# Streaming encoder step on 8 cores: part of a depthwise convolution moved from TensorE to VectorE, and the stages reordered

## Chip, cores and metric

One Trainium2 chip, 8 cores, one launch. The metric is the device time of the slowest core in microseconds (us). Each core runs the same program on its own data: one prompt stream of 8192 frames and four of the 32 running streams (128 sample frames). No data passes between cores.

## What is computed

A one-layer encoder. All of it is matmuls with 1024, 512 or 2816 wide operands, apart from a causal depthwise convolution with 31 taps, two layernorms, three rmsnorms and gates. Cut to what matters:

```python
h = rmsnorm(x, g_mix)
z = h @ w_in + b_in                      # 4096 columns: a_lin, a_gate, u, v (512 each), ga, gb (1024 each)
glu = a_lin * sigmoid(a_gate)
xc = concat([conv_hist, glu], axis=1)    # conv_hist: 30 rows
yc = depthwise_causal(xc, w_dw, b_dw)    # 31 taps, 512 channels
y_a = silu(layernorm(yc)) @ w_a_out + b_a_out
vn = layernorm(v)
y_b = (u * spatial_gating(vn, w_s, b_s)) @ w_b_out     # 128-frame chunks, 4 groups
x = x + (sigmoid(ga) * y_a + sigmoid(gb) * y_b) @ w_o
gu = rmsnorm(x, g_ffn) @ w_ffn_in
x = x + (silu(gu[:, :2816]) * gu[:, 2816:]) @ w_ffn_out
y = rmsnorm(x, g_final)
```

The outputs are y for prompt and sample, the last 30 convolution inputs of both, and vn of the sample streams.

## The kernel before

The work of a core is 17 passes: 16 prompt passes of 512 frames (T = 512, four 128-row tiles, NT = 4), then one sample pass of 128 frames (T = 128, NT = 1). A pass runs 27 weight stages in a fixed order (`build_stage_table`): a_gate, a_lin, u, v, ga0, ga1, gb0, gb1, a_out, b_out, wo0, wo1, fi0 to fi10, then six fo stages. Each stage's weights are up to 1 MB of bf16 in one of four slots of `ring`; `acquire_stage` (L553) names the slot and issues the load of the stage three places ahead. In pass 0 the weights come as f32, are scaled and cast half by half on VectorE (DVE) and ScalarE (ACT) (`produce_stage`, L496 to L541) and written to `wscr` in DRAM by a DMA from GpSimd's queue (L540); later passes load them from `wscr` on SyncE's queue (L550).

`Sched.op` (L56) sets all order. Every operation names the buffers that it reads and writes, and is appended to its engine's list. Each engine works through its list in order; an operation waits on the semaphores of the last writers and readers of its buffers. TensorE (PE) skips waits on itself (L73). DVE and ACT don't: an operation that reads what the one before it on the same engine wrote waits for that one's semaphore. PSUM is eight banks of 128x512 f32, handed out round robin by `next_bank` (L347), so a stage of four chunks takes the banks that were used two such stages ago, and waits until these are read.

Inside a prompt pass the first half is the mix (L621 to L831):

- a_gate and a_lin: 32 matmuls each (L625, L636); ACT applies the sigmoid (L629), DVE multiplies into `gl` (L640), which has 30 columns of history ahead of 512 new ones.
- the convolution (L652 to L667): for each of four channel groups 31 matmuls of 128x512 accumulate in one bank; the weights of tap k are the diagonal matrix `diag[:, k, cc, :]` and the moving operand is `gl` shifted by k. ACT copies the result to `ycsb` (L665), then moves the last 30 columns of `gl` to its front (L670).
- u (L692) and v (L705, L709). DVE takes the statistics of v from PSUM (L712, L714), `ln_finish` (L924) makes scale and bias from them (a square root on ACT, L925, two small DVE operations), ACT normalises into `vhat` (L720), DVE scales into `vg` (L733).
- `ycsb` is transposed on PE (L741), DVE takes its statistics (L744, L746), `ln_finish`, ACT writes `yctm` (L751).
- ga0 and ga1 (L760; sigmoid on ACT, L764), the spatial gating (PE L772; DVE L777 and L780, over `tsg` into `ybin`), the transposes back (L788) with the silu on ACT (L791) into `sa`, then gb0 and gb1 (L800, L804).
- a_out and b_out (L812, L818), merged on DVE into `hT` over `t1` and `t2` (L823, L826, L829), then wo (L842).

The second half is the FFN (fi: L859, L865, L870, L873; fo: L889, L895), the final norm (L906 to L914), the store of y, and the norm and transposes of the next pass (`rms_pre` L565, `rms_T` L578).

In pass 0, between a_lin and the convolution, `setup_late` (L378) loads and prepares constants: among them `wcol` (L404; the taps as a 128x4x32 f32 tile) and `diag`, built by 124 DVE multiplications of the 128x128 identity (L409). All its buffers share one tag, `CL`, so its steps run one after another, and PE's next step waits for the last.

Of the kernel before, what the change touches and what calls it, by code (L numbers as in the profile page):

```python
# [174 lines left out]
def build_program(n_prompt_pass=NPASS_PROMPT, do_sample=True, debug=False):  # L175
# [54 lines left out]
    with es:  # L230
# [358 lines left out]
        def run_pass(kind, p, xb, hook_pre=None, hook_T=None):  # L589
# [31 lines left out]
            slot, W = acquire_stage("a_gate")  # L621
            for n in range(4):
                bk = next_bank()
                for kc in range(8):
                    S.op("pe", lambda e, kc=kc, n=n, bk=bk, W=W: e.matmul(  # L625
                        psf(bk, T), lhsT=W[:, kc, n * 128:(n + 1) * 128], rhs=hT[:, kc, 0:T],
                        start=(kc == 0), stop=(kc == 7)),
                        reads=[RING[slot]] + HTall(kc), writes=[PS[bk]], signal=(kc == 7))
                S.op("act", lambda e, n=n, bk=bk: e.activation(  # L629
                    out=RR[:, 16 + n, 0:T], in_=psf(bk, T), func=AF.Sigmoid, bias=col("b_in", 4 + n)),  # L630
                    reads=[PS[bk], CONST], writes=[R[16 + n]])
            slot, W = acquire_stage("a_lin")
            for n in range(4):
                bk = next_bank()
                for kc in range(8):
                    S.op("pe", lambda e, kc=kc, n=n, bk=bk, W=W: e.matmul(  # L636
                        psf(bk, T), lhsT=W[:, kc, n * 128:(n + 1) * 128], rhs=hT[:, kc, 0:T],
                        start=(kc == 0), stop=(kc == 7)),
                        reads=[RING[slot]] + HTall(kc), writes=[PS[bk]], signal=(kc == 7))
                S.op("dve", lambda e, n=n, bk=bk: e.scalar_tensor_tensor(  # L640
                    out=gl_data(n), in0=v3(psf(bk, T)), scalar=col("b_in", n), in1=v3(RR[:, 16 + n, 0:T]),
                    op0=ALU.add, op1=ALU.mult), reads=[PS[bk], R[16 + n], CONST], writes=[GL[n]])
# [8 lines left out]
            conv_banks = []
            for cc in range(4):  # L652
                bk = next_bank()
                conv_banks.append(bk)
                for k in range(KW):
                    if sample:
                        rhs = gl[:, cc, 0:248].rearrange("p (s r) -> p s r", r=62)[:, :, k:k + 32]
                        out = psf(bk, 128).rearrange("p (s r) -> p s r", r=32)
                    else:
                        rhs = gl[:, cc, k:k + T]  # L660
                        out = psf(bk, T)
                    S.op("pe", lambda e, k=k, cc=cc, rhs=rhs, out=out: e.matmul(  # L662
                        out, lhsT=diag[:, k, cc, :], rhs=rhs, start=(k == 0), stop=(k == KW - 1)),
                        reads=[GL[cc], CL], writes=[PS[bk]], signal=(k == KW - 1))
                S.op("act", lambda e, cc=cc, bk=bk: e.activation(  # L665
                    out=ycsb[:, cc, 0:T], in_=psf(bk, T), func=AF.Identity, bias=col("b_dw", cc)),
                    reads=[PS[bk], CONST], writes=[YC[cc]])  # L667
            if not sample and not last:
                for cc in range(4):
                    S.op("act", lambda e, cc=cc: e.activation(out=gl[:, cc, 0:30], in_=gl[:, cc, T:T + 30],  # L670
                                                             func=AF.Copy), reads=[GL[cc]], writes=[GL[cc]])
            if want_state:
                bk = next_bank()
                for cc in range(4):
                    S.op("pe", lambda e, cc=cc, bk=bk: e.transpose(
                        out=ps[:, bk, cc * 128:(cc + 1) * 128], in_=glf[:, cc, :], identity=ident_f[:]),
                        reads=[GLF, CONST], writes=[PS[bk]], signal=(cc == 3))
                S.op("act", lambda e, bk=bk: e.activation(out=stf[:], in_=psf(bk), func=AF.Copy),
                     reads=[PS[bk]], writes=[STF])
                if sample:  # L680
                    for stq in range(4):
                        S.op("pool", lambda e, stq=stq: e.dma_start(
                            out=scs[30 * stq:30 * stq + 30, :], in_=stf[32 * stq + 2:32 * stq + 32, :]),
                            reads=[STF], dma="misc")
                else:
                    S.op("pool", lambda e: e.dma_start(out=scp[:, :], in_=stf[98:128, :]),
                         reads=[STF], dma="misc")
            slot, W = acquire_stage("u")
            for n in range(4):
                bk = next_bank()  # L690
                for kc in range(8):
                    S.op("pe", lambda e, kc=kc, n=n, bk=bk, W=W: e.matmul(  # L692
                        psf(bk, T), lhsT=W[:, kc, n * 128:(n + 1) * 128], rhs=hT[:, kc, 0:T],
                        start=(kc == 0), stop=(kc == 7)),
                        reads=[RING[slot]] + HTall(kc), writes=[PS[bk]], signal=(kc == 7))
                S.op("act", lambda e, n=n, bk=bk: e.activation(
                    out=usb[:, n, 0:T], in_=psf(bk, T), func=AF.Identity, bias=col("b_in", 8 + n)),
                    reads=[PS[bk], CONST], writes=[U[n]])
# [55 lines left out]
            for hh in range(2):  # L754
                slot, W = acquire_stage("ga%d" % hh)
                for n in range(4):
                    c = hh * 4 + n
                    bk = next_bank()
                    for kc in range(8):
                        S.op("pe", lambda e, kc=kc, n=n, bk=bk, W=W: e.matmul(  # L760
                            psf(bk, T), lhsT=W[:, kc, n * 128:(n + 1) * 128], rhs=hT[:, kc, 0:T],
                            start=(kc == 0), stop=(kc == 7)),
                            reads=[RING[slot]] + HTall(kc), writes=[PS[bk]], signal=(kc == 7))
                    S.op("act", lambda e, c=c, bk=bk: e.activation(  # L764
                        out=RR[:, c, 0:T], in_=psf(bk, T), func=AF.Sigmoid, bias=col("b_in", 16 + c)),
                        reads=[PS[bk], CONST], writes=[R[c]])
# [260 lines left out]
```

How the kernel before makes its waits and increments, by code:

```python
            def body(e, ops=ops):  # L119
                for waits, fn, inc in ops:
                    for sk, v in waits:
                        e.wait_ge(self.sem[sk], v)
                    if fn is None:
                        continue
                    ins = fn(e)
                    if inc is not None:
                        if isinstance(ins, (list, tuple)):
                            for i_ in ins:
                                i_.then_inc(self.sem[inc[0]], inc[1])
                        else:
                            ins.then_inc(self.sem[inc[0]], inc[1])
```

## Time and profile before

| | us |
|---|---|
| median of 2 runs | 4405.34 (4405.3 to 4405.37) |
| the profiled execution | 4408.13 |
| its span, slowest core (4) | 4406.6 |
| spans of the 8 cores | 4383.8 to 4406.6 |
| busy in the span: PE, DVE, ACT, POOL | 3877.9, 1245.8, 1313.5, 68.7 |

Each core's granted TensorE clock is 0.943 to 0.947 of full speed on average. A busy PE is counted from modelled ends, so stage lengths are better read from start to start. The profile has pass 0 from 0 to 569 us, one prompt pass about every 247 us after it, and the sample pass from 4299.6 us to the end.

### The profile page before, as it was taken

To read this page: it belongs to the slowest core of one execution; us is meant where nothing else is said; L and a number is where in the kernel's file an instruction comes from. 1 tells how busy PE (TensorE), PEld (TensorE's weight loads), DVE (VectorE), ACT (ScalarE), POOL (GpSimd) and SP (SyncE) were. 2 spreads that over 40 slices of the span, in tenths; PEclk is the share of its full clock that TensorE was granted. 3 is DMA by queue.
4 is the path that set the end of the run, shared out by engine and by line. 5 is a ranking of instruction groups with operands and counts; after the bars stand their busy time and mean duration, and the time that the engine had idled before them with its cause. 6 is when DMAs were issued, how large, how long until landed. Compare 5 with 4: busy or idle time off the path is not lost.

```text
span 4406.6 us, 52848 instructions; the slowest of 8 cores (4383.8 to 4406.6 us)
## 1 busy us (share of the span) xinstructions
PE 3877.9 (88%) x18971; PEld 1815.6 (41%) x19326; DVE 1245.8 (28%) x2286; ACT 1313.5 (30%) x2114; POOL 68.7 (2%) x125
## 2 busy tenths in 40 slices
PE   2366689999899999999899999999899999999886
PEld 0122234444444444444444444444444444444435
DVE  1332223232323223232323223232323223232322
ACT  2043232232323232232323232232323232232313
POOL 0000000000000000000000000000000000000000
PEclk7687889999999999999999999999999999999998
DMA  6077823434243343434243333434343343334346
GB/s 175 24 221 219 267 107 134 148 125 168 105 158 124 139 143 134 148 126 166 107 161 120 144 139 138 144 133 159 114 159 125 139 143 133 141 134 143 116 160 244
DMA packets 132064, 641.96 MB, mean 146 GB/s; under 512 B 11315, under 2 KB 34427, under 8 KB 73058
## 3 DMA queue, kind: packets, MB, share of 16 engines
q1 hardware_dynamic: 109362, 539.70, 35.5%
q0 software_dynamic: 22448, 98.86, 5.9%
q8 instruction: 161, 2.64, 0.2%
q14 instruction: 93, 0.76, 0.1%
HBM read 573.98 MB, written 64.53 MB: 145 GB/s over the span
## 4 chain that ended last, share of the span: by engine, by line
PE 76%; DMA 7%; DVE 7%; issue 5%; ACT 5%; DVEq 0%; ACTq 0%; SPq 0%; POOL 0%; POOLq 0%
PE ps L859 14%; PE ps L865 13%; PE ps L889 13%; PE ps L662 10%; PE ps L800 5%; PE ps L760 5%; PE ps L842 4%; PE ps L705 2%; PE ps L625 2%; PE ps L636 2%; PE ps L692 2%; DMA xa<-w_ffn_in 2%; DVE t L826 2%; ACT hT L584 1%; ACT junk L566 1%
## 5 line engine op out<-in xcount | busy, mean ns | idle before, releaser
L859 PE MATMUL ps<-hT,ring 128*128 128x512 bf16 (+1 forms) x2928 | 706.9, 384 | 75.5 <-ACT sgt L870 34.7
L865 PE MATMUL ps<-hT,ring 128*128 128x512 bf16 (+1 forms) x2928 | 686.2, 375 | 3.5 <-issue 0.2
L889 PE MATMUL ps<-ring,RR 128*128 128x512 bf16 x2811 | 620.2, 380 | 14.2 <-ACT sgt L870 5.8
L873 DVE TENSOR_TENSOR RR<-ps,sgt 128x512 bf16<-128x512 f32 (+1 forms) x374 | 249.0, 668 | 1043.6 <-PE ps L865 906.6
L870 ACT ACTIVATE sgt<-ps 128x512 bf16<-128x512 f32 (+1 forms) x374 | 214.9, 578 | 913.5 <-PE ps L859 907.3
L859 PEld LDWEIGHTS ps<-hT,ring 128*128 128x128 bf16 x2992 | 293.5, 101 | 422.4 <-issue 110.9
L662 PE MATMUL ps<-gl,diag 128*128 128x512 bf16 (+1 forms) x2075 | 438.8, 370 | 3.0 <-ACT wsTb L449 1.3
L865 PEld LDWEIGHTS ps<-hT,ring 128*128 128x128 bf16 x2992 | 292.6, 100 | 346.1 <-issue 24.5
L889 PEld LDWEIGHTS ps<-ring,RR 128*128 128x128 bf16 x2860 | 279.0, 98 | 348.4 <-issue 17.5
L760 PE MATMUL ps<-hT,ring 128*128 128x512 bf16 (+1 forms) x1057 | 252.0, 400 | 75.0 <-ACT vhat L720 68.2
L662 PEld LDWEIGHTS ps<-gl,diag 128*128 128x128 bf16 x2108 | 200.1, 97 | 239.1 <-issue 3.9
L566 ACT ACTIVATE junk<-xa 128x1024 bf16<-128x1024 f32 x130 | 136.5, 1050 | 425.1 <-DVE xa L846 399.7
L842 PE MATMUL ps<-ring,hT 128*128 128x512 bf16 x1023 | 232.6, 382 | 14.7 <-DVE hT L829 12.6
L800 PE MATMUL ps<-hT,ring 128*128 128x512 bf16 (+1 forms) x1056 | 228.7, 374 | 1.7
L895 DVE TENSOR_TENSOR xa<-ps,xa 128x512 f32<-128x512 f32 x130 | 89.7, 692 | 433.6 <-PE ps L889 433.5
L712 DVE BATCH_NORM_STATS2 st<-ps 128x6 f32<-128x512 f32 x65 | 45.4, 699 | 587.8 <-PE ps L709 586.2
L581 PE MATMUL ps<-ident_b,htm 128*128 128x128 bf16 x1040 | 81.1, 238 | 136.6 <-DVE htm L574 136.2
L760 PEld LDWEIGHTS ps<-hT,ring 128*128 128x128 bf16 x1088 | 109.1, 104 | 212.5 <-issue 115.1
L665 ACT ACTIVATE ycsb<-ps,vcol 128x512 bf16<-128x512 f32 (+1 forms) x68 | 45.5, 669 | 499.2 <-PE ps L662 499.2
L584 ACT ACTIVATE hT<-ps 128x1024 bf16<-128x1024 bf16 x130 | 122.3, 1023 | 208.2 <-PE ps L581 208.2
L842 PEld LDWEIGHTS ps<-ring,hT 128*128 128x128 bf16 x1040 | 101.9, 98 | 142.0 <-issue 26.7
L800 PEld LDWEIGHTS ps<-hT,ring 128*128 128x128 bf16 x1088 | 105.8, 100 | 117.9 <-issue 1.3
(122 smaller groups left out, 3067.0 us busy)
## 6 DMA issues: line engine op xcount, KB each, us to landing
ring<-wscr SPq DMA_DIRECT2D x432, 1024.0 KB, 4.8
xa<-xp POOLq DMA_DIRECT2D x16, 2048.0 KB, 9.7
yp<-xa POOLq DMA_DIRECT2D x64, 512.0 KB, 5.3
wscr<-ring POOLq DMA_DIRECT2D x27, 1024.0 KB, 9.5
ring<-wscr SPq DMA_DIRECT2D x32, 768.0 KB, 4.1
xa<-w_ffn_in SPq DMA_DIRECT2D x44, 512.0 KB, 7.2
xa<-w_in SPq DMA_DIRECT2D x16, 1024.0 KB, 8.5
xa<-w_ffn_out SPq DMA_DIRECT2D x10, 1024.0 KB, 8.1
```

Of the source, the lines that this page charges most:

```text
L566: S.op("act", lambda e: e.activation(out=junk[:], in_=xa[:, xb, i, :], func=AF.Square, accum_out=ss[:, which, i:i + 1]), reads=xall(xb, i) ...
L584: S.op("act", lambda e, bk=bk: e.activation(out=hT[:, :, i * 128:(i + 1) * 128], in_=psb(bk).rearrange("p (k t) -> p k t", t=128), func=AF ...
L662: S.op("pe", lambda e, k=k, cc=cc, rhs=rhs, out=out: e.matmul(out, lhsT=diag[:, k, cc, :], rhs=rhs, start=(k == 0), stop=(k == KW - 1)), r ...
L760: S.op("pe", lambda e, kc=kc, n=n, bk=bk, W=W: e.matmul(psf(bk, T), lhsT=W[:, kc, n * 128:(n + 1) * 128], rhs=hT[:, kc, 0:T], start=(kc == ...
L800: S.op("pe", lambda e, kc=kc, n=n, bk=bk, W=W: e.matmul(psf(bk, T), lhsT=W[:, kc, n * 128:(n + 1) * 128], rhs=hT[:, kc, 0:T], start=(kc == ...
L842: S.op("pe", lambda e, kc=kc, i=i, bk=bk, W=W: e.matmul(psf(bk), lhsT=hT[:, kc, i * 128:(i + 1) * 128], rhs=W[:, kc, :], start=(kc == 0), ...
L859: S.op("pe", lambda e, kc=kc, jj=jj, bk=bkg, W=W: e.matmul(psf(bk, T), lhsT=W[:, kc, jj * 128:(jj + 1) * 128], rhs=hT[:, kc, 0:T], start=( ...
L865: S.op("pe", lambda e, kc=kc, jj=jj, bk=bku, W=W: e.matmul(psf(bk, T), lhsT=W[:, kc, 256 + jj * 128:256 + (jj + 1) * 128], rhs=hT[:, kc, 0:T],
L870: S.op("act", lambda e, bk=bkg, tb=tb: e.activation(out=sgt[:, tb, 0:T], in_=psf(bk, T), func=AF.Silu), reads=[PS[bkg]], writes=[SGT[tb]])
L873: S.op("dve", lambda e, j=j, bk=bku, tb=tb: e.tensor_tensor(out=RR[:, j, 0:T], in0=psf(bk, T), in1=sgt[:, tb, 0:T], op=ALU.mult), reads=[P ...
L889: S.op("pe", lambda e, kk=kk, j=j, i=i, bk=bk, W=W: e.matmul(psf(bk), lhsT=RR[:, j, i * 128:(i + 1) * 128], rhs=W[:, kk, :], start=(j == 0 ...
L895: S.op("dve", lambda e, i=i, h=h, bk=bk: e.tensor_tensor(out=xa[:, xb, i, h * 512:(h + 1) * 512], in0=psf(bk), in1=xa[:, xb, i, h * 512:(h ...
```

## The change

Four things change, all in the mix and in `setup_late`.

1. Of the 31 taps, the first 14 (`NDVE`) are computed on DVE: per channel group one `tensor_scalar` and 13 `scalar_tensor_tensor` over 128x512 (`dve_conv`), accumulating in f32 in `tsg`, the last one written as bf16 to `t1` or `t2`. PE does the other 17 taps, and one more matmul with the identity that adds the DVE sum.
2. The order. DVE gets groups 0 and 1 ahead of u and v, groups 2 and 3 behind v's norm. PE's order becomes a_gate, a_lin, u, v, ga0, ga1, spatial gating, convolution, first chunk of gb0, transposes of `ycsb`, the other three chunks of gb0, two chunks of gb1, transposes back, two chunks of gb1, a_out.
3. `diag` is built by four GpSimd `affine_select` over 128x31x128 in place of the 124 DVE operations.
4. A helper, `fm_stage`, replaces the repeated loop over a stage's chunks; it acquires the stage when it is called, and issues a chunk's 8 matmuls and its evacuation when `ch(n)` is called.

```diff
-            for k in range(KW):
-                for cc in range(4):
-                    S.op("dve", lambda e, k=k, cc=cc: e.tensor_scalar(
-                        out=diag[:, k, cc, :], in0=ident_f[:], scalar1=wcol[:, cc, k:k + 1],
-                        scalar2=None, op0=ALU.mult), reads=CR, writes=C)
+            for cc in range(4):
+                S.op("pool", lambda e, cc=cc: e.affine_select(
+                    out=diag[:, :, cc, :], in_=wcol[:, cc, 0:KW].unsqueeze(2).to_broadcast([128, KW, 128]),
+                    pattern=[[0, KW], [-1, 128]], compare_op=ALU.is_equal, fill=0.0, base=0,
+                    channel_multiplier=1), reads=CR, writes=C)
...
+            NDVE = 14
+            accb = [t1[:, 0, :], t1[:, 1, :], t2[:, 0, :], t2[:, 1, :]]
+            ACCB = [T1[0], T1[1], T2[0], T2[1]]
...
+            def dve_conv(cc):
+                tb = cc % 2
+                acc = v3(tsg[:, tb, 0:T])
+                S.op("dve", lambda e: e.tensor_scalar(out=acc, in0=gl_tap(cc, 0), scalar1=wcol[:, cc, 0:1],
+                                                      scalar2=None, op0=ALU.mult),
+                     reads=[GL[cc], CL], writes=[TSG[tb]])
+                for k in range(1, NDVE):
+                    lastk = k == NDVE - 1
+                    out = v3(accb[cc][:, 0:T]) if lastk else acc
+                    S.op("dve", lambda e, k=k, out=out: e.scalar_tensor_tensor(
+                        out=out, in0=gl_tap(cc, k), scalar=wcol[:, cc, k:k + 1], in1=acc,
+                        op0=ALU.mult, op1=ALU.add),
+                        reads=[GL[cc], CL, TSG[tb]], writes=[ACCB[cc]] if lastk else [TSG[tb]])
+
+            dve_conv(0)
+            dve_conv(1)
...
+            ch = fm_stage("u", ev_u)
+            for n in range(4):
+                ch(n)
+
             slot, W = acquire_stage("v")
...
+            dve_conv(2)
+            dve_conv(3)
+
+            for hh in range(2):
...
+                ch = fm_stage("ga%d" % hh, ev_ga)
...
+            for cc in range(4):
+                bk = next_bank()
+                for k in range(NDVE, KW):
...
+                    S.op("pe", lambda e, k=k, cc=cc, out=out: e.matmul(
+                        out, lhsT=diag[:, k, cc, :], rhs=gl_tap(cc, k), start=(k == NDVE), stop=False),
+                        reads=[GL[cc], CL], writes=[PS[bk]], signal=False)
+                S.op("pe", lambda e, cc=cc, bk=bk: e.matmul(
+                    psf(bk, T), lhsT=ident_b[:], rhs=accb[cc][:, 0:T], start=False, stop=True),
+                    reads=[ACCB[cc], CONST], writes=[PS[bk]], signal=True)
...
+            ch0 = fm_stage("gb0", ev_gb_of(0))
+            ch0(0)
             tbanks = []
             for i in range(NT):
...
+            for n in range(1, 4):
+                ch0(n)
+            ch1 = fm_stage("gb1", ev_gb_of(1))
+            ch1(0)
+            ch1(1)
             for cc in range(4):
...
+            ch1(2)
+            ch1(3)
             slot_a, Wa = acquire_stage("a_out")
```

The operations of v's norm, the spatial gating, the transposes and all that follows a_out are unchanged in themselves.

## Rows read from the trace of the kernel before

**Rows 1.** The page, part 4: the chain that ended last, by engine.
```profile
PE 76%; DMA 7%; DVE 7%; issue 5%; ACT 5%; DVEq 0%; ACTq 0%; SPq 0%; POOL 0%; POOLq 0%
```
**Rows 2.** Windows, three passes: us, busy PE PEld DVE ACT POOL, clock, DMA, GB/s.
```profile
0.00:569.00 569.00, 277.33 (x1183) 123.50 (x1205) 164.26 (x383) 160.53 (x251) 22.01 (x43) 0.77 0.59 183
...
2054.90:2302.80 247.90, 235.08 (x1132) 108.82 (x1153) 70.55 (x122) 75.00 (x120) 2.89 (x5) 0.97 0.38 138
...
4299.60:4406.60 107.00, 71.12 (x827) 57.35 (x827) 24.79 (x75) 31.03 (x71) 3.13 (x6) 0.82 0.70 251
```
**Rows 3.** Timeline of PE, mix of one steady pass (start, length, instruction, [idle before]).
```profile
2068.86 26.98 PE L662 MATMUL ps<-gl,diag 128*128 128x512 bf16 x122
2095.68 7.07 PE L692 MATMUL ps<-hT,ring 128*128 128x512 bf16 x31
...
2111.17 1.07 PE L741 MATMUL ps<-ident_b,ycsb 128*128 128x128 bf16 x16
2116.05 7.98 PE L760 MATMUL ps<-hT,ring 128*128 128x512 bf16 x31 [3.82 <-ACT vhat L720]
2124.28 7.07 PE L760 MATMUL ps<-hT,ring 128*128 128x512 bf16 x31 [0.25 <-ACT yctm L751]
...
2146.78 1.03 PE L812 MATMUL ps<-sa,ring 128*128 128x512 bf16 x4
```
**Rows 4.** Windows: the microsecond behind the wait at L760 (columns as in rows 2).
```profile
2116.00:2117.00 1.00, 0.95 (x3) 0.40 (x3) 0.89 (x2) 0.72 (x2) 0.00 (x0) 0.50 0.00 0
```
**Rows 5.** Groups of DVE by shape (count, busy us, mean ns, idle before).
```profile
L914 DVE SCALAR_TENSOR_TENSOR xa<-xa,rs_,gfb 128x1024 f32<-128x1024 f32 x65 | 83.5, 1284 | 6.8
...
L526 DVE TENSOR_SCALAR ring<-xa,vcol 128x512 bf16<-128x512 f32 x76 | 36.8, 484 | 191.8 <-ACT ring L534 72.9 <-DMA xa<-w_ffn_in 60.8 <-DMA xa<-w_in 58.1
L409 DVE TENSOR_SCALAR diag<-ident_f,wcol 128x128 bf16<-128x128 f32 x124 | 35.5, 286 | 15.4 <-ACT wcol L404 2.0 <-DVE diag L409 0.4
```
**Rows 6.** Timeline of DVE, same pass.
```profile
2118.53 0.69 DVE L744 BATCH_NORM_STATS2 st<-ps 128x6 f32<-128x512 bf16 x1
...
2131.68 0.69 DVE L777 TENSOR_TENSOR tsg<-ps,cst 128x512 f32<-128x512 f32 x1 [8.52 <-PE ps L772]
2132.47 0.69 DVE L780 TENSOR_TENSOR ybin<-tsg,usb 128x512 bf16<-128x512 f32 x1
2133.08 0.68 DVE L777 TENSOR_TENSOR tsg<-ps,cst 128x512 f32<-128x512 f32 x1
...
2150.34 0.74 DVE L823 SCALAR_TENSOR_TENSOR t<-ps,vcol,RR 128x512 bf16<-128x512 f32 x1
2151.00 0.68 DVE L826 TENSOR_TENSOR t<-ps,RR 128x512 bf16<-128x512 f32 x1
```
**Rows 7.** Timeline of ACT, same pass.
```profile
2112.40 1.28 ACT L925 ACT_TABLE_LOAD   x1 [8.88 <-DVE mv L714]
...
2114.65 1.45 ACT L720 ACTIVATE vhat<-ps,lnb,lr 128x512 f32<-128x512 f32 x2 [0.65 <-DVE lnb L930]
...
2122.30 0.30 ACT L925 ACTIVATE lsd<-mv,epst 128x4 f32<-128x4 f32 x1 [4.49 <-DVE mv L746]
2123.25 2.79 ACT L751 ACTIVATE yctm<-ps,lnb,lr 128x512 bf16<-128x512 bf16 x4 [0.65 <-DVE lnb L930]
...
2127.35 4.78 ACT L764 ACTIVATE RR<-ps,vcol 128x512 bf16<-128x512 f32 x8
```
**Rows 8.** Groups of POOL (count, busy us, mean ns, idle before).
```profile
L412 POOL TENSOR_SCALAR_AFFINE_SELECT stf<-stf 128x512 f32<-128x512 f32 x1 | 0.6, 632 | 77.5 <-DVE diag L409 77.5
```
**Rows 9.** Timeline of PE in pass 0, behind the building of `diag`.
```profile
166.33 1.09 PE L417 MATMUL ps<-ident_f,stf 128*128 128x128 f32 x4 [50.44 <-POOL stf L412]
```
**Rows 10.** Timeline of PE in the sample pass.
```profile
4301.49 7.34 PE L662 MATMUL ps<-gl,diag 128*128 128x128 bf16 x124
...
4331.11 0.39 PE L812 MATMUL ps<-sa,ring 128*128 128x128 bf16 x4
...
4339.90 3.13 PE L842 MATMUL ps<-ring,hT 128*128 128x512 bf16 x8 [1.29 <-DMA ring<-wscr]
```

More of the change, by code:

```diff
@@ L619, in v3 @@
                 return ap.rearrange("p (s r) -> p s r", r=32) if sample else ap
[L621 to L629, printed above, removed]
+            NDVE = 14
@@ new lines, in run_pass, with fm_stage, chunk @@
+            accb = [t1[:, 0, :], t1[:, 1, :], t2[:, 0, :], t2[:, 1, :]]
+            ACCB = [T1[0], T1[1], T2[0], T2[1]]
+            def fm_stage(name, evac):
+                slot, W = acquire_stage(name)
+                def chunk(n):
+                    bk = next_bank()
+                    for kc in range(8):
+                        S.op("pe", lambda e, kc=kc, n=n, bk=bk, W=W: e.matmul(
+                            psf(bk, T), lhsT=W[:, kc, n * 128:(n + 1) * 128], rhs=hT[:, kc, 0:T],
+                            start=(kc == 0), stop=(kc == 7)),
+                            reads=[RING[slot]] + HTall(kc), writes=[PS[bk]], signal=(kc == 7))
+                    evac(n, bk)
+                return chunk
@@ L630, in run_pass, with ev_gate @@
+            def ev_gate(n, bk):
+                S.op("act", lambda e: e.activation(
                     out=RR[:, 16 + n, 0:T], in_=psf(bk, T), func=AF.Sigmoid, bias=col("b_in", 4 + n)),
                     reads=[PS[bk], CONST], writes=[R[16 + n]])
-            slot, W = acquire_stage("a_lin")
+            ch = fm_stage("a_gate", ev_gate)
             for n in range(4):
[L634 to L640, printed above, removed]
+                ch(n)
@@ L641, in run_pass, with ev_lin @@
+            def ev_lin(n, bk):
+                S.op("dve", lambda e: e.scalar_tensor_tensor(
                     out=gl_data(n), in0=v3(psf(bk, T)), scalar=col("b_in", n), in1=v3(RR[:, 16 + n, 0:T]),
@@ L650, in run_pass @@
                 setup_late()
[L651 to L679, printed above, removed]
-                if sample:
[L681 to L696, printed above, removed]
+            def gl_tap(cc, k):
+                if sample:
+                    return gl[:, cc, 0:248].rearrange("p (s r) -> p s r", r=62)[:, :, k:k + 32]
+                return gl[:, cc, k:k + T]
@@ L697, in run_pass, with ev_u @@
+            dve_conv(0)
+            dve_conv(1)
+            def ev_u(n, bk):
+                S.op("act", lambda e: e.activation(
                     out=usb[:, n, 0:T], in_=psf(bk, T), func=AF.Identity, bias=col("b_in", 8 + n)),
                     reads=[PS[bk], CONST], writes=[U[n]])
+            ch = fm_stage("u", ev_u)
+            for n in range(4):
+                ch(n)
             slot, W = acquire_stage("v")
@@ L735, in run_pass, with ev_ga @@
                         reads=[VH[vb], CL], writes=[VG[i]])
-            tbanks = []
-            for i in range(NT):
-                bk = next_bank()
-                tbanks.append(bk)
-                for cc in range(4):
-                    S.op("pe", lambda e, cc=cc, i=i, bk=bk: e.transpose(
-                        out=psb(bk)[:, cc * 128:(cc + 1) * 128], in_=ycsb[:, cc, i * 128:(i + 1) * 128],
-                        identity=ident_b[:]), reads=[YC[cc], CONST], writes=[PS[bk]], signal=(cc == 3))
-                S.op("dve", lambda e, i=i, bk=bk: e.bn_stats(out=st6[:, 1, i, :], in_=psb(bk)[:, 0:512]),
-                     reads=[PS[bk]], writes=[ST6[1, i]])
-                S.op("dve", lambda e, i=i: e.bn_aggr(out=mv[:, 1, i, :], in_=st6[:, 1, i, :]),
-                     reads=[ST6[1, i]], writes=[MV[1]])
-            ln_finish(1, NT)
-            for i in range(NT):
-                bk = tbanks[i]
-                S.op("act", lambda e, i=i, bk=bk: e.activation(
-                    out=yctm[:, i, :], in_=psb(bk)[:, 0:512], func=AF.Identity, scale=lr[:, 1, i:i + 1],
-                    bias=lnb[:, 1, i:i + 1]), reads=[PS[bk], LR[1], LNB[1]], writes=[YT[i]])
+            dve_conv(2)
+            dve_conv(3)
             for hh in range(2):
-                slot, W = acquire_stage("ga%d" % hh)
-                for n in range(4):
+                def ev_ga(n, bk, hh=hh):
                     c = hh * 4 + n
[L758 to L764, printed above, removed]
+                    S.op("act", lambda e: e.activation(
                         out=RR[:, c, 0:T], in_=psf(bk, T), func=AF.Sigmoid, bias=col("b_in", 16 + c)),
                         reads=[PS[bk], CONST], writes=[R[c]])
+                ch = fm_stage("ga%d" % hh, ev_ga)
+                for n in range(4):
+                    ch(n)
             wsx = wsTb if sample else wsT
@@ new lines, in run_pass @@
+                S.op("pe", lambda e, cc=cc, bk=bk: e.matmul(
+                    psf(bk, T), lhsT=ident_b[:], rhs=accb[cc][:, 0:T], start=False, stop=True),
+                    reads=[ACCB[cc], CONST], writes=[PS[bk]], signal=True)
+                S.op("act", lambda e, cc=cc, bk=bk: e.activation(
+                    out=ycsb[:, cc, 0:T], in_=psf(bk, T), func=AF.Identity, bias=col("b_dw", cc)),
+                    reads=[PS[bk], CONST], writes=[YC[cc]])
+            if not sample and not last:
+                for cc in range(4):
+                    S.op("act", lambda e, cc=cc: e.activation(out=gl[:, cc, 0:30], in_=gl[:, cc, T:T + 30],
+                                                             func=AF.Copy), reads=[GL[cc]], writes=[GL[cc]])
@@ new lines, in run_pass @@
+            if want_state:
+                bk = next_bank()
+                for cc in range(4):
+                    S.op("pe", lambda e, cc=cc, bk=bk: e.transpose(
+                        out=ps[:, bk, cc * 128:(cc + 1) * 128], in_=glf[:, cc, :], identity=ident_f[:]),
+                        reads=[GLF, CONST], writes=[PS[bk]], signal=(cc == 3))
+                S.op("act", lambda e, bk=bk: e.activation(out=stf[:], in_=psf(bk), func=AF.Copy),
+                     reads=[PS[bk]], writes=[STF])
+                if sample:
+                    for stq in range(4):
+                        S.op("pool", lambda e, stq=stq: e.dma_start(
+                            out=scs[30 * stq:30 * stq + 30, :], in_=stf[32 * stq + 2:32 * stq + 32, :]),
+                            reads=[STF], dma="misc")
+                else:
+                    S.op("pool", lambda e: e.dma_start(out=scp[:, :], in_=stf[98:128, :]),
+                         reads=[STF], dma="misc")
@@ new lines, in ev_gb_of, with ev_gb @@
+            def ev_gb_of(hh):
+                def ev_gb(n, bk):
+                    c = hh * 4 + n
+                    S.op("act", lambda e: e.activation(
+                        out=RR[:, 8 + c, 0:T], in_=psf(bk, T), func=AF.Sigmoid, bias=col("b_in", 24 + c)),
+                        reads=[PS[bk], CONST], writes=[R[8 + c]])
+                return ev_gb
+            ch0 = fm_stage("gb0", ev_gb_of(0))
+            ch0(0)
+            tbanks = []
+            for i in range(NT):
+                bk = next_bank()
+                tbanks.append(bk)
+                for cc in range(4):
+                    S.op("pe", lambda e, cc=cc, i=i, bk=bk: e.transpose(
+                        out=psb(bk)[:, cc * 128:(cc + 1) * 128], in_=ycsb[:, cc, i * 128:(i + 1) * 128],
+                        identity=ident_b[:]), reads=[YC[cc], CONST], writes=[PS[bk]], signal=(cc == 3))
+                S.op("dve", lambda e, i=i, bk=bk: e.bn_stats(out=st6[:, 1, i, :], in_=psb(bk)[:, 0:512]),
+                     reads=[PS[bk]], writes=[ST6[1, i]])
+                S.op("dve", lambda e, i=i: e.bn_aggr(out=mv[:, 1, i, :], in_=st6[:, 1, i, :]),
+                     reads=[ST6[1, i]], writes=[MV[1]])
@@ new lines, in run_pass @@
+            ln_finish(1, NT)
+            for i in range(NT):
+                bk = tbanks[i]
+                S.op("act", lambda e, i=i, bk=bk: e.activation(
+                    out=yctm[:, i, :], in_=psb(bk)[:, 0:512], func=AF.Identity, scale=lr[:, 1, i:i + 1],
+                    bias=lnb[:, 1, i:i + 1]), reads=[PS[bk], LR[1], LNB[1]], writes=[YT[i]])
+            for n in range(1, 4):
[3 more added lines that the diff above has]
+            ch1(1)
@@ L787, in run_pass @@
+            for cc in range(4):
+                bk = next_bank()
                 for i in range(NT):
```

21 lines of the change are left out of this document (7 added, 14 removed).

## The prediction

> **What bounds the kernel now.** Read the chain by engine first [rows 1]: TensorE (PE) holds 76% of it, every other engine and the DMA 7% or less. The windows then say that this isn't one case but three [rows 2]. Pass 0 takes 569 us with PE busy for 277 of them: it is paced by preparing weights. Fifteen prompt passes take about 247 us each, PE busy 235 of 248, DVE only 70.6: here 1 us more or less on PE's path counts 15 times. The sample pass (107 us) has PE at 71 us and the DMA at 70%: weight loads. The timeline of PE then shows the mix of a steady pass [rows 3]. From the end of a_lin (2068.86, my t = 0) to a_out (2146.78) are 77.9 us, in which 124 tap matmuls take 26.8 (0.216 each), so a 32-matmul stage 6.9; u and v together 15.5. There is one real hole: PE waits 3.8 us for `vhat`, since ga0 wants the banks that v still holds. Behind it the granted clock is 0.50 [rows 4], the 1.2 GHz level: the 32 matmuls from about 2115.6 (one record is missing ahead of 2116.05) to 2124.0 take 8.4 in place of 6.9. So that hole costs 3.8 + 1.5, and with the 0.25 behind it 5.6 us a pass.
>
> **What PE is relieved of.** 52 fewer 128x512 matmuls a pass (4 x (31 - 18)), 52 x 0.216 = 11.2 us. If nothing else moved, 16 x 11.2 = 180 us, 4%.
>
> **What DVE takes on.** 56 operations a pass. No row is a `scalar_tensor_tensor` from SBUF at 512 columns, but two lie on either side: 1024 columns from SBUF take 1.284 us [rows 5], 512 columns with one operand in PSUM 0.74 [rows 6]; both are 0.217 plus 1.04 ns a column, so 0.75. Each tap reads the sum that the tap before it wrote, so it waits for that one's semaphore. What such a wait costs shows in the gating: L780 reads what L777 wrote and starts 0.79 behind it, the next L777 reads nothing of L780 and starts 0.61 behind it, at the same 0.69 length [rows 6]. The 124 `diag` operations are the same kind of chain: 0.286 long, 15.4 us idle between them, 0.12 each at most [rows 5]. I take 0.75 + 0.105 = 0.855 a tap. The near ends are 0.84 (independent step 0.66, L823 to L826, plus the 0.18 of the gating) and this; the far ends are 0.66 (no wait at all) and 1.39 (a tap as long as L914). The first tap has one tensor operand: 0.484 like L526 plus 0.105. A group is 0.59 + 12 x 0.855 + 0.66 = 11.5 us, two groups 23.0, all four 46. DVE has the room over a pass, but these 23 us stand in its queue ahead of v's statistics, and again ahead of the gating. That decides the case.
>
> **The steady mix, walked through.** DVE starts groups 0 and 1 at t = 1.0 and ends them at 24.0. PE does u and v until 15.5 and ga0 until 22.4, in the banks that u has left; ga1 needs v's banks. v's statistics start on DVE only at 24.0: four tiles to the square root 3.8 (2118.53 to 2122.30), a table load on ACT 1.3, 0.95 more to the first normalisation [rows 6, 7], so `vhat` starts at 30.0 and PE goes on 1.0 later, at 31.0. The wait is 8.6 where it was 3.8. ga1 with the same clock loss ends at 39.4, the gating at 40.3 (16 small matmuls, 0.9 start to start), the convolution's first three groups at 52.0 (18 x 0.216 = 3.9 each), 17 taps of the fourth at 55.7. DVE: `vg` is done 3.9 behind the start of `vhat` (2114.65 to 2118.53), groups 2 and 3 run from 33.9 to 57.0. The fourth group's identity matmul waits 1.4 for that.
>
> Only now does DVE come to the gating's four tiles, 1.4 each [rows 6]; it lets their banks go at 57.7, 59.1, 60.5 and 61.9. The first chunk of gb0 and three of the four `ycsb` transposes use just these banks: PE waits 0.4, 0.9 and 1.2, and ends them at 62.3. Statistics from 62.5; 6.0 us on (3.8 + 1.3 + 0.95: with sigmoids between, ACT must load the square root's table again) `yctm` starts at 68.5 and ends at 71.3 [rows 7]. PE fills that with five chunks of gb, 8.6 us, to 71.2. ACT then loads the sigmoid's table, does five sigmoids at 0.60, loads the silu's table, and does four silus in 2.8: the last at 79.8. The fourth transpose back waits 1.2 for a bank, the last two gb chunks 0.5, and a_out 1.8 for the last silu. a_out is in effect at 79.2 against 77.9: 1.3 later. As a balance: 11.2 of matmuls and 5.6 of old waits go, 17.9 of new waits come. I add 0.7, half of one more stretch at 1.2 GHz as behind L760, for PE's broken work between 57 and 80. So +2.0 a pass, 15 x 2.0 = +30. By the near ends of the tap this moves by under 1 us a pass.
>
> A rule stands against the price of the wait. The Trainium skill, "VectorE: DVE Perf Modes", section "The DRAIN you can't avoid", says that a semaphore between chained DVE operations costs nothing (8 copies took the same 13.88 us with it and without). The trace disagrees: 0.79 against 0.61 in [rows 6]. By the rule the taps would go at their independent pace, the first rival's sum.
>
> **Pass 0.** The 124 `diag` operations are 124 x (0.286 + 0.106) = 49 us on the path: GpSimd waits 77.5 us, the most of it for them, and PE 50.4 behind that [rows 8, 9]. Four GpSimd selects come instead. One of 128x512 took 0.632 us [rows 8]; 31 x 128 = 3968 columns at that rate are 4.9, four 20 us. So setup ends 29 earlier. Against that, DVE's 46 us of taps stand among its weight casts, which pace this pass; of PE's 27 us of taps ahead of u, which held up ACT's casts, it is rid. Put in order, ga1's cast is ready 34 earlier, gb1's 16. I take -15, with ends of -29 (all the setup kept) and +10 (selects at twice the price and the taps paid in part).
>
> **Sample pass.** A 128-column tap is 0.75 - 384 x 1.04 ns = 0.35, plus 0.105. The same walk (two groups 12, v's norm 6, two groups 12, then gating, norm and silu 11) brings a_out to 42 us behind a_lin, where it stood at 30 (4301.5 to 4331.1), and gb1 about 10 later. At 4339.9 PE waits for a load that could only start when gb1 had left its slot [rows 10]; from there loads set the pace, so +10; ends 0 and +14.
>
> Everything else is at nothing. ga0's sigmoids stand behind v's square root in ACT's queue, but their banks are wanted only at 39.4. SyncE's loads keep their order; six stages now run back to back, one 1 MB load per 6.9 us, which is the FFN's own pace. GpSimd's stores of the convolution state move behind the gating, in the last two passes alone, and nobody waits for them.
>
> **Sum.** 30 - 15 + 10 = +25 on the profiled execution's 4408.1 (span 4406.6): 4433. That execution is 2.8 above the median of the runs, so I forecast 4430. About 2% (88 us) is what a measurement of this kernel can tell from no change.
>
> **Rivals.**
> *The wait between taps is free.* Then 0.66 a tap: two groups 18.5. PE's wait ahead of ga1 is 4.1, the convolution waits for nothing, the gating's banks are free in time, and a_out comes at 70.4: 7.5 earlier, 6.8 with the clock's 0.7. 15 x -6.8 - 5 = -107, 4298. For it: DVE has the free time. Against it: both chains in [rows 5, 6] pay for their waits. It would also be the outcome if anything else let DVE keep the walk's pace with 10 us to spare.
> *The clock stays at 1.2 GHz.* PE's work from 57 to 80 is in pieces with seven waits between. If the clock that fell behind one wait [rows 4] stays down there, 12 us of gb chunks take 24; some 4.5 of that lie in waits, so +8 a pass: 15 x 9.3 - 5 = +135, about 4540. It decides from 4.9 us a pass on. For it: the clock fell behind a 3.8 us hole; against it: it came back within 3 us as matmuls went on, and the chunks here come five together.
> *The tap is longer,* for its mixed bf16 and f32 operands or odd offsets: over 2% from 0.93 a tap on, and at 1.39 it is +450. Nothing in the trace speaks for it, since L780 mixes the types at the usual 0.69.
> *The change doesn't do what it says:* PE's matmuls fall by 52 a pass in any case; what may not come is the time.
>
> **How the numbers follow.** Forecast case (within 2%): 0.67. Free wait or another gain of that size: 0.14. Clock held down: 0.14; longer taps: 0.05. The forecast's own range is 4385 to 4485 (2 us a pass either way and the ends of pass 0). For 8 in 10 it reaches to the first rival and to the clock's: 4300 to 4520.
>
> **What would show it.** Right: L760's wait for `vhat` near 8.6 a pass; taps 0.75 long with 0.1 idle between; a wait for the DVE sum and for L777 in PE's list; the sigmoid's and square root's tables loaded twice a pass; steady passes of 249. Wrong: taps at 0.66 start to start, passes at or under 241, or a granted clock of a pass under 0.93.

## The result, and the profile after

The changed kernel takes 4437.7 us (median) against 4405.3, a quotient of 1.007; the ratio of the means over the executions is 1.009, with a 95% interval of 1.0057 to 1.0123. It is slower by about 1%, 7.7 us above the forecast of 4430, and inside what was forecast as no change. In the profiled execution of the changed kernel one die ran its last passes at a lower granted clock (span 4479.0 on core 4, 4429.1 on core 1), in that of the first experiment most of its passes, so sums over the whole span are taken from core 1 of every kernel, which is on the other die; core 1's span was 4400.3 before.

Where the 28.8 us of core 1 come from, measured between DVE's first writes to `gl` in successive passes (the "mix" is from the start of the last of the four writes to the first merge into `t1`):

| core 1, us | before | after | difference | forecast |
|---|---|---|---|---|
| start and pass 0, to the first write of pass 1 | 577.5 | 565.5 | -12.0 | -15 |
| passes 1 to 15 together | 3719.4 | 3745.8 | +26.4 | +30 |
| sample pass, to the end | 103.4 | 117.8 | +14.4 | +10 |
| mix of a steady pass, mean of 14 | 79.1 | 80.3 | +1.2 | +2.0 |
| steady pass, mean of 14 | 247.3 | 249.1 | +1.8 | +2.0 |

The chain by engine, part 4 of the page of the changed kernel (core 4, the slowest), answers to [rows 1]:

```profile
PE 56%; DVE 22%; issue 8%; ACT 7%; DMA 6%; DVEq 1%; POOL 0%; ACTq 0%; SPq 0%; POOLq 0%
```

PE fell from 76% to 56% and DVE rose from 7% to 22% (on core 1 from 74% to 51% and from 7% to 23%): the work did move, but it moved along the path and not off it. DVE is busy for 110.6 of the 249 us of a steady pass, so it was never short of time over the pass. The timeline of PE on core 4, in a pass in mid-run, shows where (start, length, instruction, idle before; L631 is the shared line of all stages of the mix; it answers to [rows 3]):

```profile
2060.90 20.88 PE L631 MATMUL ps<-hT,ring 128*128 128x512 bf16 x94
2081.62 1.89 PE L698 MATMUL ps<-ring,hT 128*128 128x512 bf16 x8
...
2090.21 7.08 PE L631 MATMUL ps<-hT,ring 128*128 128x512 bf16 x31
2105.79 8.40 PE L631 MATMUL ps<-hT,ring 128*128 128x512 bf16 x32 [8.50 <-ACT vhat L713]
2114.03 1.06 PE L748 MATMUL ps<-wsT,vg 128*128 128x128 bf16 x16
...
2132.26 0.38 PE L772 MATMUL ps<-t,ident_b 128*128 128x512 bf16 x1 [1.82 <-DVE t L676]
2132.86 1.89 PE L631 MATMUL ps<-hT,ring 128*128 128x512 bf16 x8 [0.23 <-DVE tsg L753]
...
2135.66 0.38 PE L813 MATMUL ps<-ident_b,ycsb 128*128 128x128 bf16 x4 [0.69 <-DVE tsg L753]
2137.06 0.61 PE L813 MATMUL ps<-ident_b,ycsb 128*128 128x128 bf16 x8 [1.02 <-DVE tsg L753]
...
2148.56 0.38 PE L834 MATMUL ps<-ident_b,yctm 128*128 128x128 bf16 x4 [1.19 <-ACT RR L802]
2149.35 3.40 PE L631 MATMUL ps<-hT,ring 128*128 128x512 bf16 x15 [0.41 <-ACT RR L802]
...
2154.97 0.38 PE L847 MATMUL ps<-sa,ring 128*128 128x512 bf16 x1 [0.29 <-ACT sa L837]
2155.18 1.02 PE L853 MATMUL ps<-ybin,ring 128*128 128x512 bf16 x4
```

u ends at 2081.6, so a_lin ended 6.9 earlier, at 2074.7. Between there and a_out PE waits where the walk put its waits: 8.50 ahead of ga1 (8.6 forecast), 1.82 for the DVE sum (1.4), then for the gating's banks, for a sigmoid's bank, and for the silu. Why ga1 waits stands in DVE's timeline, in the same stretch:

```profile
2075.72 0.48 DVE L670 TENSOR_SCALAR tsg<-gl,wcol 128x512 f32<-128x512 bf16 x1
2076.30 10.16 DVE L676 SCALAR_TENSOR_TENSOR tsg<-gl,wcol,tsg 128x512 f32<-128x512 bf16 x12
2086.56 0.75 DVE L676 SCALAR_TENSOR_TENSOR t<-gl,wcol,tsg 128x512 bf16<-128x512 bf16 x1
2087.23 0.48 DVE L670 TENSOR_SCALAR tsg<-gl,wcol 128x512 f32<-128x512 bf16 x1
...
2098.76 0.69 DVE L705 BATCH_NORM_STATS2 st<-ps 128x6 f32<-128x512 f32 x1
...
2108.99 0.48 DVE L670 TENSOR_SCALAR tsg<-gl,wcol 128x512 f32<-128x512 bf16 x1
...
2131.36 0.75 DVE L676 SCALAR_TENSOR_TENSOR t<-gl,wcol,tsg 128x512 bf16<-128x512 bf16 x1
2132.03 0.68 DVE L753 TENSOR_TENSOR tsg<-ps,cst 128x512 f32<-128x512 f32 x1
```

DVE stands still in it only for the waits of v's norm (1.8 us for the square root, 1.6 for `vhat`) and for 0.1 us ahead of each dependent operation: from 2075.7 on it goes from tap to tap, comes to v's statistics at 2098.8, 8.6 after v's last matmul, and to the gating at 2132.0, 17 after PE had done its matmuls there. Twelve taps go by from 2076.30 to 2086.56, 0.855 each from start to start. The groups of DVE (count, busy us, mean ns, idle before) have that for all of the span:

```profile
L676 DVE SCALAR_TENSOR_TENSOR tsg<-gl,wcol,tsg 128x512 f32<-128x512 bf16 x768 | 577.1, 751 | 81.1 <-DVE tsg L676 1.4
```

0.751 long, and 81.1 / 768 = 0.106 of idle ahead of each: the forecast's 0.75 + 0.105.

ACT shows the second half of the cost, the tail behind the convolution (answers to [rows 7]):

```profile
2141.39 1.28 ACT L960 ACT_TABLE_LOAD   x1 [5.85 <-DVE mv L818]
...
2143.63 2.78 ACT L823 ACTIVATE yctm<-ps,lnb,lr 128x512 bf16<-128x512 bf16 x4 [0.65 <-DVE lnb L965]
2146.43 1.28 ACT L802 ACT_TABLE_LOAD   x1
2147.72 3.00 ACT L802 ACTIVATE RR<-ps,vcol 128x512 bf16<-128x512 f32 x5
2150.74 1.28 ACT L837 ACT_TABLE_LOAD   x1
2152.04 2.79 ACT L837 ACTIVATE sa<-ps,vcol 128x512 bf16<-128x512 bf16 x4
2154.84 1.28 ACT L802 ACT_TABLE_LOAD   x1
```

From 2141.4 to 2154.8 ACT does nothing but what the walk listed, without a gap but for the norm's two small DVE steps, and a_out waits for its last silu. Of the granted clock the windows say (columns as in [rows 2], length first):

```profile
2105.60:2106.60 1.00, 0.81 (x3) 0.29 (x4) 0.69 (x1) 0.72 (x2) 0.00 (x0) 0.50 0.00 0
2130.00:2156.00 26.00, 19.42 (x106) 8.96 (x106) 11.16 (x22) 15.72 (x24) 0.00 (x0) 1.00 0.18 68
```

Behind the 8.5 us wait it is 0.50, the 1.2 GHz level, as it was behind the 3.8 us wait before [rows 4], and ga1 takes 8.24 to its next stage's start where 6.9 is full speed. Here the pass shown is one of three such among the 14 steady passes of core 4. In the other eleven the low clock lasts longer, ga1 takes 9.6 to 9.85, and the wait for the DVE sum is under 0.1. Two passes earlier, same core (timeline, then the window of ga1):

```profile
1607.62 10.00 PE L631 MATMUL ps<-hT,ring 128*128 128x512 bf16 x32 [8.50 <-ACT vhat L713]
1617.46 1.06 PE L748 MATMUL ps<-wsT,vg 128*128 128x128 bf16 x16
...
1633.75 0.38 PE L772 MATMUL ps<-t,ident_b 128*128 128x512 bf16 x1
...
1608.00:1617.80 9.80, 9.80 (x39) 4.04 (x37) 8.61 (x13) 7.23 (x12) 0.00 (x0) 0.71 0.00 1
```

The mix is as long in either kind of pass (80.1 to 80.5 on core 1): what PE loses there in clock, it would otherwise have spent waiting for DVE's last sum. In the broken stretch from 2130 to 2156, of which the rival of the low clock spoke, it is 1.00.

### The profile page after: what moved, and what is told of

Its sections match the earlier page's. It is cut to its first block, busy times and chain, and to the rows that moved or that the text cites. A ratio compares the mean times of both kernels' runs of the same rounds, so it can differ in the third digit from the quotient of the medians.

```text
span 4479.0 us, 52725 instructions; the slowest of 8 cores (4416.8 to 4479.0 us)
## 1 busy us (share of the span) xinstructions
PE 3810.0 (85%) x18103; PEld 1756.9 (39%) x18442; DVE 1875.0 (42%) x3114; ACT 1357.0 (30%) x2148; POOL 83.4 (2%) x129
## 4 chain that ended last, share of the span: by engine, by line
PE 56%; DVE 22%; issue 8%; ACT 7%; DMA 6%; DVEq 1%; POOL 0%; ACTq 0%; SPq 0%; POOLq 0%
PE ps L894 14%; PE ps L924 13%; PE ps L900 13%; DVE tsg L676 13%; PE ps L631 6%; PE ps L877 4%; DMA xa<-w_ffn_in 2%; PE ps L853 2%; PE ps L847 2%; ACT hT L584 1%; ACT junk L566 1%; DMA xa<-w_in 1%; DVE st L705 1%; DVE xa L881 1%; DVE t L861 1%
## 5 line engine op out<-in xcount | busy, mean ns | idle before, releaser
L631 PE MATMUL ps<-hT,ring 128*128 128x512 bf16 (+1 forms) x3728 | 860.7, 390 | 185.6 <-ACT vhat L713 144.4
L894 PE MATMUL ps<-hT,ring 128*128 128x512 bf16 (+1 forms) x2928 | 718.3, 388 | 71.9 <-ACT sgt L905 34.3
L900 PE MATMUL ps<-hT,ring 128*128 128x512 bf16 (+1 forms) x2928 | 704.2, 383 | 3.5
L924 PE MATMUL ps<-ring,RR 128*128 128x512 bf16 x2811 | 641.5, 389 | 15.9 <-ACT sgt L905 7.3
L676 DVE SCALAR_TENSOR_TENSOR tsg<-gl,wcol,tsg 128x512 f32<-128x512 bf16 (+1 forms) x816 | 593.9, 728 | 86.1 <-DVE tsg L676 1.4
L631 PEld LDWEIGHTS ps<-hT,ring 128*128 128x128 bf16 x3808 | 375.7, 103 | 648.1 <-issue 300.0
L894 PEld LDWEIGHTS ps<-hT,ring 128*128 128x128 bf16 x2992 | 295.7, 102 | 426.0 <-issue 136.0
L900 PEld LDWEIGHTS ps<-hT,ring 128*128 128x128 bf16 x2992 | 297.1, 102 | 360.7 <-issue 67.0
L769 PE MATMUL ps<-gl,diag 128*128 128x512 bf16 (+1 forms) x1124 | 252.8, 377 | 10.3 <-ACT RR L736 8.6
L858 DVE SCALAR_TENSOR_TENSOR t<-ps,vcol,RR 128x512 bf16<-128x512 f32 (+1 forms) x136 | 98.3, 723 | 185.9 <-PE ps L847 185.8
L769 PEld LDWEIGHTS ps<-gl,diag 128*128 128x128 bf16 x1156 | 111.8, 100 | 138.7 <-issue 21.9
L847 PE MATMUL ps<-sa,ring 128*128 128x512 bf16 (+1 forms) x528 | 146.0, 380 | 22.6 <-ACT sa L837 21.1
```

Of the source, the lines that this page charges most:

```text
L631: S.op("pe", lambda e, kc=kc, n=n, bk=bk, W=W: e.matmul(psf(bk, T), lhsT=W[:, kc, n * 128:(n + 1) * 128], rhs=hT[:, kc, 0:T], start=(kc == ...
L676: S.op("dve", lambda e, k=k, out=out: e.scalar_tensor_tensor(out=out, in0=gl_tap(cc, k), scalar=wcol[:, cc, k:k + 1], in1=acc, op0=ALU.mul ...
L769: S.op("pe", lambda e, k=k, cc=cc, out=out: e.matmul(out, lhsT=diag[:, k, cc, :], rhs=gl_tap(cc, k), start=(k == NDVE), stop=False), reads ...
L847: S.op("pe", lambda e, kc=kc, c=c, bk=bka: e.matmul(psf(bk, T), lhsT=Wa[:, kc, c * 128:(c + 1) * 128], rhs=sa[:, kc, 0:T], start=(kc == 0) ...
L894: S.op("pe", lambda e, kc=kc, jj=jj, bk=bkg, W=W: e.matmul(psf(bk, T), lhsT=W[:, kc, jj * 128:(jj + 1) * 128], rhs=hT[:, kc, 0:T], start=( ...
L900: S.op("pe", lambda e, kc=kc, jj=jj, bk=bku, W=W: e.matmul(psf(bk, T), lhsT=W[:, kc, 256 + jj * 128:256 + (jj + 1) * 128], rhs=hT[:, kc, 0:T],
```

## Experiments

All runs are compared with the kernel before on the same chip. Theory A is the prediction's: the taps' length in DVE's in-order queue, ahead of v's norm and of the gating, costs PE more than the 52 matmuls that it is rid of. The rivals are that the new order costs (B), and that a tap is long in itself and its wait free (C).

**First: the wait between the taps.** The same taps, two groups alternating, so that the operation just ahead is never the one a tap waits for:

```diff
-            def dve_conv(cc):
-                tb = cc % 2
...
-                for k in range(1, NDVE):
...
+            def dve_conv(ccs):
+                for k in range(NDVE):
+                    for cc in ccs:
+                        tb = cc % 2
...
-            dve_conv(0)
-            dve_conv(1)
+            dve_conv((0, 1))
...
-            dve_conv(2)
-            dve_conv(3)
+            dve_conv((2, 3))
```

> The changed kernel, with the DVE taps of two channel groups issued alternately (group 0 tap k, group 1 tap k), so that a tap no longer waits for the operation just before it. Same operations, same sums. Theory A (DVE's in-order queue: 0.855 us a dependent tap stands ahead of v's statistics and of the gating): a tap then steps at the independent 0.66, two groups take 19.0 in place of 23.0, PE's wait ahead of ga1 falls from 8.5 to 3.6, the wait for the DVE sum goes, a_out comes 10.0 us earlier a pass; 15 x -10.0, the sample pass -9, pass 0 -6: 4437.7 - 165 = 4273. Theory B (the taps are covered by PE's work, and the new order with its split norm, gating and silu is what costs): no change, 4425 to 4440. Theory C (a tap is long in itself, its wait costs nothing): no change in the step, 4430 to 4440.

Measured: ratio 0.968 (0.966 to 0.970), or 4262 by 4402 of before. A's number holds to 11 us, B and C fall. Group of all taps, core 1:

```profile
L680 DVE SCALAR_TENSOR_TENSOR tsg<-gl,wcol,tsg 128x512 f32<-128x512 bf16 x768 | 511.5, 743 | 0.0
```

and DVE's timeline in one pass:

```profile
1789.34 14.00 DVE L680 SCALAR_TENSOR_TENSOR tsg<-gl,wcol,tsg 128x512 f32<-128x512 bf16 x21
1803.26 1.40 DVE L680 SCALAR_TENSOR_TENSOR t<-gl,wcol,tsg 128x512 bf16<-128x512 bf16 x2
```

Each tap is recorded nearly as long as ever, 0.743, but the idle is gone, and the taps overlap in the record: (1803.26 - 1789.34) / 21 = 0.663 from start to start. So 0.19 us of every dependent tap was wait. The mix falls from 80.3 to 70.9. PE's wait ahead of ga1, with 3.6 expected:

```profile
1783.70 8.59 PE L631 MATMUL ps<-hT,ring 128*128 128x512 bf16 x32 [3.48 <-ACT vhat L716]
```

**Second: fewer taps.**

```diff
-            NDVE = 14
+            NDVE = 8
```

> The changed kernel with 8 taps on DVE in place of 14 (23 on PE). Theory A: two groups take 12.8 us on DVE, v's statistics are no longer late, the wait ahead of ga1 and the wait for the DVE sum go to 0, the gating's banks are free in time; PE has 24 more matmuls, 5.2 us; by the same walk a_out comes at 67.5 in place of 79.1: 15 x -11.5, the sample pass -10, pass 0 -10: 4437.7 - 193 = 4245. Theory B (the order costs, the taps are covered): PE's 24 matmuls come on top, 16 x 5.2 = +83: 4520.

Measured: 0.9675 (0.9654 to 0.9696), or 4259 by 4402. Taking 24 taps a pass back to PE (5.2 us) makes the kernel 179 us faster than the changed one. B is out by sign. A's sum is 14 us low, and its walk more than that: a steady pass is 10.2 shorter where 11.5 was expected (some 19 us over 15 passes), while pass 0 gave 18.9 on core 1 where 10 was expected. The mix is 70.7 where the walk gave 68.6 (67.5, and 1.1 for the other place of measuring, as in the changed kernel). The reason is in the tail. With no wait ahead of it, the norm of `yc` starts with the transposes, and these stand behind the first chunk of gb0; I had let it start with the end of the convolution. PE's first chunk behind the convolution, and DVE's first statistics, core 1:

```profile
1797.24 1.89 PE L631 MATMUL ps<-hT,ring 128*128 128x512 bf16 x8
...
1799.46 0.70 DVE L816 BATCH_NORM_STATS2 st<-ps 128x6 f32<-128x512 bf16 x1 [11.09 <-PE ps L813]
```

They are 2.2 apart. With 2.0 for that the walk gives 69.5 + 1.1 = 70.6. In the first experiment it gave 69.1 + 1.1 for the 70.9 measured.

**Third: the order alone.** No taps on DVE, no identity matmul, everything else as changed:

```diff
-            dve_conv(0)
-            dve_conv(1)
...
-            dve_conv(2)
-            dve_conv(3)
...
-                S.op("pe", lambda e, cc=cc, bk=bk: e.matmul(
-                    psf(bk, T), lhsT=ident_b[:], rhs=accb[cc][:, 0:T], start=False, stop=True),
```

> The changed kernel with no taps on DVE: all 31 on PE, no identity matmul, the new order and the GpSimd selects kept. Theory A: v's norm is covered by ga0, no wait ahead of ga1, the convolution's 26.8 us are all PE's; a_out at 73.6 in place of 79.1 (and of 77.9 before the change): 15 x -5.5, the sample pass -14, pass 0 -10: 4437.7 - 107 = 4331. So the order alone would be worth 4 us a pass, and the 14 taps in it a loss of 5.5. Theory B: PE's 52 matmuls come back, 16 x 11.2 = +180: 4617; the order alone would lose against the kernel before.

Measured: 0.985 (0.983 to 0.986), or 4334 by 4402. So the order (with the selects) is a gain, of 68 us on the kernel before, and the 14 taps put into it are a loss of some 104 on that. On core 1 the 15 prompt passes are 26 us shorter than before, and the rest of the gain is in pass 0. That the sum comes within 3 us of A's 4331 is luck. A steady pass is 3.4 shorter than in the changed kernel and not 5.5, since the norm of `yc` starts late here too (73.6 + 2.0 + 1.1 is 76.7 for the mix, 76.8 measured), and pass 0 is 48 shorter on core 1 and not 10. The mix is 76.8 against 79.1 before: ga0 now covers v's norm and the old 3.8 us hole is gone, while the tail gives part of it back. Pass 0 on core 1 (first write to first write) is 434.0, where it was 481.3 with the taps. (The sixth run has the same pass 0, and there it took 443.9; so the taps cost it 37 to 47 us.)

**Fourth: the selects alone,** in the kernel before (the first hunk of the change, nothing else).

> The kernel before with one part of the change: the diagonal matrices built by four GpSimd selects in place of 124 DVE operations. Theory A: the selects took 15.3 us in the changed kernel where the DVE chain took 49, setup stands on the path of pass 0, so all of the 34 us stay: 4405.3 - 34 = 4371. Rival: pass 0 is paced by its weight loads and casts, which could go on under the longer setup, so half or nothing stays: 4388 to 4405.

Measured: 0.992 (0.990 to 0.994), or 4366 by 4402, 36 us. All of the shorter setup stays, and the rival falls. The group of POOL in the changed kernel, core 1:

```profile
L408 POOL TENSOR_SCALAR_AFFINE_SELECT diag<-wcol 128x3968 bf16<-128x3968 f32 x4 | 14.9, 3716 | 28.6 <-ACT wcol L404 28.2
```

Four of 3.72 us each, 14.9 in all, stand where the DVE chain took 49.

**Fifth: the wait ahead of ga1 by itself.** All four groups behind v's norm:

```diff
-            dve_conv(0)
-            dve_conv(1)
...
-            dve_conv(2)
-            dve_conv(3)
+            for cc in range(4):
+                dve_conv(cc)
```

> The changed kernel with all four groups of DVE taps behind v's norm, none ahead of it. Theory A (what counts is the whole length of DVE's queue, 46 us of dependent taps with v's norm and the gating in it): the wait ahead of ga1 goes, but the taps start at 22.9 and end at 69 in place of 57, so PE waits for the DVE sum in each group, and the gating's banks come free 12 us later: a_out 12 us later a pass, and some 2 to 4 more where the clock falls behind these waits: 4437.7 + 15 x 12 to 16 = 4620 to 4680. Rival (the 8.5 us wait ahead of ga1 is the loss by itself): it is gone, 15 x -8.5 - 20 for the clock behind it = 4290.

Measured: 4611.2 and 4609.9 us, beside 4400.7 to 4406.8 of the kernel before; some 173 slower than the changed kernel. The mix is 92.2, 11.9 longer (12 forecast). Who PE waited for, core 1 (total, times, longest):

```profile
PE ps L770 <- DVE t L676: 301.8, 64, 7.8
```

The wait ahead of ga1 is no longer in that list's first rows, and PE waits for the DVE sum in all 64 groups. The clock cost nothing on top, and 4610 is just under the 4620: a steady pass is 11.5 longer, no more than the mix. The clock did fall behind the new waits (0.69 on core 1 from 1656.5 to 1690 of one pass), but in that stretch PE stood waiting for DVE's sums in any case. The biggest hole in PE's timeline wasn't a loss that could be taken out by itself. Closing it opened others, since PE then waited for DVE in each group.

**Sixth: a version that beats both.** The first experiment's alternating taps, 11 of them, and none in pass 0 and the sample pass, where they had cost 37 to 47 and 13 us (the identity matmul is left out there too):

```diff
-            NDVE = 14
+            NDVE = 0 if (sample or first) else 11
```

> Taps issued alternately as in the first experiment, 11 of them on DVE in place of 14, and none in pass 0 and the sample pass (there all 31 on PE, no identity matmul). Theory A: two groups take 14.9 us, so v's norm is in time; PE has 12 more matmuls, 2.6 us; by the walk, with the start of the second norm put right by the runs so far, a_out at 66.9 in place of 79.1, 15 x -12.2 = -183; pass 0 as in the run without taps, -47, the sample pass -13: 4437.7 - 243 = 4195. Rival (below some 70 us the mix is set by the tail of norm and silu, whatever the taps): no gain in the steady passes over the run with 8 taps, -150 in all there: 4228.

Measured: 0.952 (0.950 to 0.954), or 4192.6 by 4402.9 of before. The mix is 68.2 (66.9 + 1.1 by the walk), a steady pass 236.3, pass 0 443.9, the sample pass 102.9. The chain by engine, part 4 of its page:

```profile
PE 73%; ACT 7%; DMA 7%; DVE 6%; issue 5%; POOL 0%; DVEq 0%; ACTq 0%; SPq 0%; POOLq 0%
```

DVE is back at 6%: 44 taps a pass now lie beside PE's work. What remains in the mix is the tail behind the convolution; that wasn't taken further.

## Why the prediction was right

**The price of a tap** was the step that decided: 0.855, measured 0.751 + 0.106. By the independent 0.66 the forecast would have been 4298, and the alternating order does reach that and a little more (4262).

**The walk** of the steady mix, counted from the end of a_lin (2074.7), beside the pass shown:

| | forecast | measured |
|---|---|---|
| DVE comes to v's statistics | 24.0 | 24.1 |
| first `vhat` | 30.0 | 30.1 |
| PE goes on with ga1 | 31.0 | 31.1 |
| ga1 ends | 39.4 | 39.3 |
| DVE comes to the gating | 56.9 | 57.3 |
| transposes of `ycsb` end | 62.3 | 62.8 |
| `yctm` starts | 68.5 | 68.9 |
| last silu ends | 79.8 | 80.1 |

In this pass DVE's second half started 0.4 late, since the third and fourth `vhat` and `vg` waited for each other a little longer, and that is kept to the end. The agreement on ga1 is in part luck. In eleven of core 4's 14 steady passes ga1 ends some 1.5 later than in this one, so the walk's 1.5 for the clock was too small there and its 1.4 of wait for the DVE sum too large; the two cancel, because DVE's taps end that stretch either way. What holds in every pass is DVE's part of the table. Two of the prediction's sums are off by tenths without effect: 62.3 + 8.6 is 70.9, not 71.2, and its balance comes to 1.1 where the walk has 1.3.

**The clock's 0.7** was put in the wrong place. Nothing of it is in the tail of the mix (1.00 from 2130 to 2156). A steady pass nevertheless grew 0.6 more than its mix did. That lies in the fi stages: from their first matmul to the first of fo they took 77.3 to 78.9 in the 14 steady passes of the kernel before, and 78.4 to 78.8 in those after (core 1). The granted clock tells the two lengths apart. Windows of fi on core 1, two passes before, then one after (columns as in [rows 2]):

```profile
1688.10:1765.50 77.40, 77.40 (x352) 34.77 (x353) 14.53 (x21) 15.18 (x24) 0.00 (x0) 0.98 0.42 133
2429.60:2508.30 78.70, 78.68 (x352) 35.07 (x353) 14.53 (x21) 14.88 (x24) 0.00 (x0) 0.96 0.35 131
2182.00:2260.40 78.40, 78.40 (x352) 34.98 (x353) 14.53 (x21) 15.16 (x24) 0.00 (x0) 0.97 0.36 131
```

So the clock did cost about the 0.7, but in stages of which the prediction said nothing. Why nearly all passes of the changed kernel get the longer low stretch there isn't shown.

**Pass 0** came to -12 for -15 out of larger terms, and the experiments hold them apart. The cores of one execution differ by up to 18 us in this pass, so here are medians over the eight, from first write to first write: 486.3 before, 448.8 with the selects alone, 440.8 and 442.4 with the new order too and no taps, 477.0 with the taps. The selects give 37 (29 forecast; a select took 3.72 and not 4.9). The order gives some 7 more and the taps take 35 back, 28 together where the forecast had 14. The two misses partly cancel, which is luck.

**The sample pass** was undersized: +14.4 for +10. The mix itself grew from 29.6 to 44.0, by 14.4 where the walk said 12, and none of it was made up in the loads behind it, of which I had hoped for 2.

**The rivals.** The free wait was wrong for this kernel and right as a lever. The low clock in the broken tail didn't occur; the granted clock did fall from 0.945 to 0.930 over core 1's span, but around ga1 and in fi. The longer tap didn't either: mixed bf16 and f32 operands at even and odd offsets all take 0.75. The rule that the prediction set against the price of the wait, in the Trainium skill ("VectorE: DVE Perf Modes", "The DRAIN you can't avoid"), is that a semaphore between chained operations costs nothing. The runs measure otherwise for a wait on the operation just ahead: the same 768 taps a core stand 0.855 apart with that wait, and 0.663 where each waits for the one before that.
